# Delta stage of a two-block transformer: who forms the scan inputs and the decay differences, and in what pieces

**Profile.** How to read it: one execution, slowest core, us unless ns; L and a number is a source line. 1 busy time by engine, 2 the same in 40 slices (tenths; PEclk the granted TensorE clock), 3 DMA queues, 4 the chain that set the end, 5 groups by cost and what they waited for, 6 DMA issues and landing times. The chain is left out here.

```text
span 4332.2 us, 54605 instructions
## 1 busy us (share of the span) xinstructions
PE 3899.2 (90%) x20807; PEld 3275.0 (76%) x20807; DVE 2022.4 (47%) x3433; ACT 1901.9 (44%) x3305; POOL 1090.6 (25%) x596
## 2 busy tenths in 40 slices
PE   8989998879959999996788875897999999999998
PEld 6879996757737777875677864897888778888886
DVE  4358774277745222322667667674234232000353
ACT  5248766257746555331454444564224242111232
POOL 0034430010012333220333343213532011212341
PEclk9999998789979999998889897998999999999999
DMA  3743214489954232222221212114643023212342
GB/s 124 257 129 104 54 40 146 169 339 420 421 222 145 91 105 84 90 88 79 55 77 43 77 55 79 55 35 155 220 142 119 31 96 114 83 62 82 129 146 102
DMA packets 337173, 548.38 MB, mean 127 GB/s; under 512 B 117091, under 2 KB 210147, under 8 KB 325859
## 3 DMA queue, kind: packets, MB, share of 16 engines
q1 hardware_dynamic: 318988, 478.76, 33.0%
q10 hardware_dynamic: 10720, 39.85, 2.3%
q0 software_dynamic: 7200, 26.22, 1.6%
HBM read 400.63 MB, written 144.11 MB: 126 GB/s over the span
## 5 line engine op out<-in xcount | busy, mean ns | idle before, releaser
L3391 POOL TENSOR_TENSOR end_w_lo<-end_w_raw,end_w_hi 128x1024 fp32r<-128x1024 f32 x144 | 353.5, 2464 | 837.7 <-ACT end_w_hi L3580 837.6
L3823 PE MATMUL end_ps<-end_xT_hi,end_w_hi 128*128 128x512 f32 (+1 forms) x896 | 345.3, 385 | 4.2 <-DVE end_xT_lo L3420 2.4
L3823 PE MATMUL end_ps<-end_xT_lo,end_w_hi 128*128 128x512 f32 (+1 forms) x896 | 343.3, 383 | 0.0
L3823 PE MATMUL end_ps<-end_xT_hi,end_w_lo 128*128 128x512 f32 (+1 forms) x896 | 343.2, 383 | 0.0
L3580 ACT ACTIVATE end_w_hi<-end_w_raw 128x1024 fp32r<-128x1024 f32 x144 | 150.2, 1056 | 269.3 <-PE end_ps L3823 139.0
L2736 POOL TENSOR_TENSOR mid_w_lo<-mid_w_raw,mid_w_hi 128x1024 fp32r<-128x1024 f32 (+1 forms) x64 | 153.0, 2395 | 406.6 <-ACT mid_w_hi L2924 406.6
L3094 PE MATMUL mid_ps<-mid_w_hi,mid_xT_hi 128*128 128x512 f32 x576 | 229.3, 398 | 1.8 <-DVE mid_xT_lo L2798 1.8
L3552 DVE TENSOR_TENSOR end_rows<-end_rows,end_ps 128x512 f32<-128x512 f32 x44 | 30.3, 688 | 417.5 <-PE end_ps L3823 417.5
L3094 PE MATMUL mid_ps<-mid_w_lo,mid_xT_hi 128*128 128x512 f32 x576 | 224.9, 391 | 0.0
L3094 PE MATMUL mid_ps<-mid_w_hi,mid_xT_lo 128*128 128x512 f32 x576 | 224.9, 390 | 0.0
L3823 PE MATMUL end_ps<-end_w_hi,end_xT_hi 128*128 128x512 f32 x544 | 214.4, 394 | 0.0
(11 more groups left out here) (585 smaller groups left out, 10472.3 us busy)
## 6 DMA issues: line engine op xcount, KB each, us to landing
moe_wgu<-in_w_gate_up SPq DMA_DIRECT2D x34, 2048.0 KB, 11.7
moe_wd<-in_w_down SPq DMA_DIRECT2D x34, 1024.0 KB, 14.1
mid_w_raw<-in_w_in SPq DMA_DIRECT2D x60, 512.0 KB, 3.9
end_w_raw<-in_w_ffn_in SPq DMA_DIRECT2D x88, 256.0 KB, 3.1
end_w_raw<-in_w_ffn_out SPq DMA_DIRECT2D x44, 512.0 KB, 3.6
expert_rows<-moe_out ACTq DMA_DIRECT2D x34, 512.0 KB, 11.4
in_tail<-mid_y SPq DMA_DIRECT2D x56, 256.0 KB, 2.1
qkvT<-mid_conv SPq DMA_DIRECT2D x24, 512.0 KB, 4.5
```

The costliest lines, as they stand in the source:

```text
L3391: pool.tensor_tensor(halves(w_lo, piece), w_raw[:, 2 * q:2 * q + 2], halves(w_hi, piece).bitcast(F32), ALU.subtract).then_inc(w_split, 1)
L3823: ins = pe.matmul(o_, lhsT, rhs, start=(k == 0 and part == 0), stop=(k == KC - 1 and part == 2))
```

**Starting point.**

| What | Value |
|---|---|
| median of 3 runs | 4330.96 us (4327.16 to 4335.42) |
| profiled execution, its own time | 4334.06 us |
| its span | 4332.2 us |
| busy over the span: PE / DVE / ACT / POOL | 90% / 47% / 44% / 25% |
| busy in 2200 to 2300 us, within the delta stage: PE / DVE / ACT / POOL | 88.32 / 66.63 / 45.49 / 33.40 us of 100 |
| granted TensorE clock in that stretch | 0.90 of full speed |

**Reference program.**

```python
g = jnp.cumsum(g.reshape(B, H, N, CHUNK), axis=-1)
diff = g[..., :, None] - g[..., None, :]
decay = jnp.where(tri, jnp.exp(jnp.where(tri, diff, 0.0)), 0.0)
L = jnp.where(strict, jnp.einsum("bhncd,bhnsd->bhncs", k_beta, k) * decay, 0.0)
t_inv = lax.linalg.triangular_solve(eye + L, ..., left_side=True, lower=True, unit_diagonal=True)
u = jnp.einsum("bhncs,bhnsd->bhncd", t_inv, v_beta)
w = jnp.einsum("bhncs,bhnsd->bhncd", t_inv, k_beta * jnp.exp(g)[..., None])
qk = jnp.where(tri, jnp.einsum("bhncd,bhnsd->bhncs", q, k) * decay, 0.0)
q_g = q * jnp.exp(g)[..., None]
k_d = k * jnp.exp(g_last[..., None] - g)[..., None]

def step(S, xs):
    qg_c, kd_c, u_c, w_c, qk_c, dl_c = xs
    v_new = u_c - jnp.einsum("bhcd,bhde->bhce", w_c, S)
    o = jnp.einsum("bhcd,bhde->bhce", qg_c, S) + jnp.einsum("bhcs,bhse->bhce", qk_c, v_new)
    S = S * dl_c[..., None, None] + jnp.einsum("bhcd,bhce->bhde", kd_c, v_new)
    return S, o
```

**Patch.**

`relate` goes: VectorE subtracts the row's own value and clips in one instruction, chunk by chunk (eight instructions of 128x128 for a block where two of 128x512 stood). The mask's sign is turned round to suit. The clips move from positions 28 to 31 to positions 32 to 35, behind the copies of the last level; the exponentials move behind the evictions of the closing products. `kd` is formed by ScalarE, two units at every second position of the scan, and `qg` by GpSimd unit by unit, each as soon as the scan step that read the old one is done; both scan inputs were formed whole, behind the last scan step. The clearing of `inv` follows the queries. Two of the turns and copies of keys and the exponential of the whole rows move forward by one to two positions. The rotary tables get a buffer of their own in place of `diff`.

```diff
-        out.append(FAR * (j < i))
+        out.append(-FAR * (j < i))
...
-        GRAM_AT, TURN_AT, KEEP_AT = (1, 3, 5, 7), (10, 12, 24, 25), (11, 13, 25, 26)
+        GRAM_AT, TURN_AT, KEEP_AT = (1, 3, 5, 7), (10, 12, 22, 24), (11, 13, 23, 25)
-        DECAY_AT, SQUARE_AT, SPREAD_AT, EXP_AT = (2, 4, 6, 8), (10, 12, 14, 16), (28, 29, 30, 31), (32, 33, 34, 35)
+        DECAY_AT, SQUARE_AT, SPREAD_AT = (2, 4, 6, 8), (10, 12, 14, 16), (32, 33, 34, 35)
...
 gpsimd
-                def relate(h, b):
...
-                    pool.tensor_tensor(diff[:, b], rows, cols, ALU.subtract).then_inc(rel_done, 1)
-                def scan_inputs(h):
-                    if h:
-                        pool.wait_ge(sd_done, NI * h)
+                def scan_inputs(h, c):
+                    if c == 0:
+                        pool.wait_ge(tok_done, 4 * (h + 1))
+                        pool.wait_ge(eg_done, h + 1)
                     for d in range(2):
-                        ins = pool.tensor_tensor(kd[:, d * NT:(d + 1) * NT], ktok[:], by(h, E_REST, d), ALU.mult)
-                    ins.then_inc(kd_done, 1)
-                    pool.wait_ge(eg_done, h + 1)
-                    for d in range(2):
-                        ins = pool.tensor_tensor(qg[:, d * NT:(d + 1) * NT], qk[:, h % 2, :, 1], EGB[:, d].rearrange("p (t c) -> p t c", c=P), ALU.mult)
-                    ins.then_inc(qg_done, 1)
+                        t = chunk_at(c, d)
+                        k = d * NT + t
+                        if h:
+                            pool.wait_ge(sd_done, NI * (h - 1) + 2 * c + d + 1)
+                        pool.tensor_tensor(qg[:, k], qk[:, h % 2, t, 1], EGB[:, d, t * P:(t + 1) * P], ALU.mult).then_inc(qg_done, 1)
...
                 for w in range(H):
                     values(w)
                     if w:
                         weigh_z(w - 1)
+                    for c in range(NT):
+                        scan_inputs(w, c)
+                        if w + 1 == H:
+                            if c in (0, 1, 5):
+                                square_rows((0, 1, 5).index(c))
+                            if c in (3, 7):
+                                cross_products(c // 4)
                     if w + 1 < H:
                         clear(w + 1)
-                    else:
-                        square_rows(0)
-                        square_rows(1)
-                        cross_products(0)
-                        square_rows(2)
-                        cross_products(1)
-                    scan_inputs(w)
-                    if w + 2 < H:
-                        for b in range(NB):
-                            relate(w + 2, b)
...
 vector
                 def spread(h, b):
-                    dve.wait_ge(rel_done, NB * h + b + 1)
-                    d = b // (NB // 2)
-                    dve.tensor_scalar(E[:, b, 0], diff[:, b], 0.0, None, ALU.max)
-                    dve.scalar_tensor_tensor(out=E[:, b, 1], in0=diff[:, b], scalar=0.0, op0=ALU.min, op1=ALU.subtract,
-                                             in1=masks[:, d].unsqueeze(1).to_broadcast([P, 4, P])).then_inc(spread_done, 1)
+                    if b == 0:
+                        dve.wait_ge(gb_in, 32 * (h + 1))
+                        dve.wait_ge(vec_in[h % 3], 16 * (h // 3 + 1))
+                    d, t0 = b // 2, b % 2 * 4
+                    for n in range(4):
+                        row, own = GB[:, d, (t0 + n) * P:(t0 + n + 1) * P], vec[:, h % 3, G_, d, t0 + n:t0 + n + 1]
+                        dve.tensor_scalar(E[:, b, 0, n], row, own, 0.0, ALU.subtract, ALU.max)
+                        ins = dve.scalar_tensor_tensor(out=E[:, b, 1, n], in0=row, scalar=own, op0=ALU.subtract, op1=ALU.min, in1=masks[:, d])
+                    ins.then_inc(spread_done, 1)
...
 scalar
+                def rest_keys(h, c):
+                    for d in range(2):
+                        t = chunk_at(c, d)
+                        if h:
+                            act.wait_ge(sd_done, NI * (h - 1) + 2 * c + d + 1)
+                        act.activation(kd[:, d * NT + t], ktok[:, t], ACT.Copy, scale=vec[:, h % 3, E_REST, d, t:t + 1]).then_inc(kd_done, 1)
...
+                        if 2 <= i <= 16 and i % 2 == 0:
+                            rest_keys(w, i // 2 - 1)
...
-                            if i == 23:
+                            if i == 21:
                                 decay_rows(w + 1)
                             if i in KEEP_AT:
                                 keep_tok(w + 1, KEEP_AT.index(i))
-                            if w + 2 < H and i in EXP_AT:
-                                exponents(w + 2, EXP_AT.index(i))
...
                             act.activation(block4(dst, b), bank(uw_bank(2 * b + m)), ACT.Copy).then_inc(uw_copied, 1)
+                        if w + 2 < H:
+                            exponents(w + 2, b)
...
 tensor, scan
-                        if c == 0:
-                            pe.wait_ge(kd_done, h + 1)
-                            pe.wait_ge(qg_done, h + 1)
+                        pe.wait_ge(kd_done, n)
+                        pe.wait_ge(qg_done, n)
                         pe.wait_ge(vn_done, n)
```

More of the change, by code:

```diff
@@ L1297, in delta @@
         E = st.sb("E", [P, NB, 2, 4, P])
-        diff = st.sb("diff", [P, NB, 4, P])
+        row_tables = st.sb("row_tables", [P, 2, 4, P])
         L, inv = (st.sb(n, [P, 2, NI, P]) for n in ("L", "inv"))
@@ L1323, in delta @@
         row_w = L_blocks[:, RH:RH + 2]
-        row_cs, row_sn = (diff[:, m].rearrange("p n c -> p (n c)").rearrange("p (t g n) -> p t g n", g=2, n=N4) for m in range(2))
+        row_cs, row_sn = (row_tables[:, m].rearrange("p n c -> p (n c)").rearrange("p (t g n) -> p t g n", g=2, n=N4) for m in range(2))
         row_sq = g_blocks(GB)[:, 0:RH]
@@ L1345, in delta @@
         eps_set, turned, tok_done, grams, grams_kept = (st.sem(s) for s in ("eps_set", "turned", "tok_done", "grams", "grams_kept"))
-        rel_done, spread_done, exp_done, L_set, zero_set, eg_done = (
-            st.sem(s) for s in ("rel_done", "spread_done", "exp_done", "L_set", "zero_set", "eg_done"))
+        spread_done, exp_done, L_set, zero_set, eg_done = (
+            st.sem(s) for s in ("spread_done", "exp_done", "L_set", "zero_set", "eg_done"))
         lower_out, inv_in = st.sems_of("lower_out", 2), st.sems_of("inv_in", 2)
@@ L1397, in load_qk @@
                     if h >= 2:
-                        sp.wait_ge(qg_done, h - 1)
+                        sp.wait_ge(qg_done, NI * (h - 1))
                     for j, m in ((1, 0), (0, 1)):
@@ L1407, in load_rows @@
                         sp.wait_ge(S_done, NI * (h - 2))
-                        sp.wait_ge(kd_done, h - 2)
+                        sp.wait_ge(kd_done, NI * (h - 2))
                     sp.dma_start(vec[:, h % 3], vectors[h]).then_inc(vec_in[h % 3], 16)
@@ L1411, in load_rows @@
                         sp.wait_ge(eg_done, h)
-                        sp.wait_ge(rel_done, NB * h)
+                        sp.wait_ge(spread_done, NB * h)
                     for d in range(2):
@@ L1458, in load_rows_in @@
                     if t == 0:
-                        sp.wait_ge(qg_done, H - 1)
+                        sp.wait_ge(qg_done, NI * (H - 1))
                     if t == 1:
@@ L1462, in load_rows_in @@
                     if t == 5:
-                        sp.wait_ge(qg_done, H)
-                        sp.wait_ge(kd_done, H)
+                        sp.wait_ge(qg_done, NI * H)
+                        sp.wait_ge(kd_done, NI * H)
                     sp.dma_start(row_x[t], rows_in[t]).then_inc(row_in[t], 16)
@@ L1508, in _ @@
                 pool.memset(eps[:], EPS).then_inc(eps_set, 1)
-                def relate(h, b):
-                    if b == 0:
-                        pool.wait_ge(gb_in, 32 * (h + 1))
-                        pool.wait_ge(vec_in[h % 3], 16 * (h // 3 + 1))
-                    if h:
[L1515 to L1518, removed]
-                    pool.tensor_tensor(diff[:, b], rows, cols, ALU.subtract).then_inc(rel_done, 1)
                 def clear(h):
@@ L1569, in cross_products @@
                     pool.tensor_tensor(row_prod[3], x2, row_table(row_cs, t), ALU.mult).then_inc(row_pb, 1)
-                for b in range(NB):
-                    relate(0, b)
                 clear(0)
-                for b in range(NB):
-                    relate(1, b)
                 for w in range(H):
@@ L1782, in keep_tok @@
                     if h and i == 2:
-                        act.wait_ge(kd_done, h)
+                        act.wait_ge(kd_done, NI * h)
+                    if i == 2 and h:
+                        act.wait_ge(bvk_done, 4 * h)
                     act.wait_ge(turned, 4 * h + i + 1)
@@ L1789, in decay_rows @@
                     if h:
-                        act.wait_ge(qg_done, h)
+                        act.wait_ge(qg_done, NI * h)
```

**Estimate beforehand.** TensorE was taken to be fed by short VectorE steps, a pass's second half hanging on VectorE. Gains of 4.4, 2.9 and 2.5 us less 2.5 and 1 left 6.3 us a pass, about 42 over six to seven: 4289 us, range 4266 to 4316.

**Effect.** The edit saved 1.3% of the run time.

The changed kernel takes 4276.35 us (median of 4, 4271.58 to 4283.04), the kernel before in the same runs 4333.19 us. The ratio is 0.9871, with a 95% interval of 0.9853 to 0.9890: 57 us less by the medians, where 42 had been forecast.

A forecast was written before the change was run, and what follows sets the result against it.

The forecast's parts named there:

- the differences' collision: Delta stage: GpSimd's differences and VectorE's SBUF steps stand in each other's way; removing this gains about 2.5 us a pass.
- The main cause: Behind the last scan step: GpSimd forming keys and queries holds up VectorE's solve steps; TensorE waits 4.37 us for copies.
- The second cause: End of a pass: four clips of 1.1 us precede the copies releasing the closing products; TensorE waits 2.92 us.
- The solve: Triangular solve in each pass: removing GpSimd's block of keys and queries gains 4.4 us a pass.
- The wait of 2.92 us: End of a pass: TensorE's wait behind the clips; moving them gains 2.9 us or somewhat more a pass.
- The clips' stretching of the closing products: End of a pass: clips cut into eight pieces between the last copies cost 2 to 3 us, counted as 2.5.
- ScalarE's extra copies: ScalarE now makes the keys; its extra copies give back 1 us a pass.
- The start: Start of the kernel: forecast, together with the last pass, to roughly balance.
- the last pass: Last per-head pass of the delta stage: forecast, together with the start, to roughly balance.

**Why the prediction was right, and where its sum was off.**

The change made the kernel 57 us faster (ratio 0.9871, 0.9853 to 0.9890); 4289 us was forecast, 4276.35 us measured, inside the range of 4266 to 4316. Both causes that were forecast are shown by runs. The sum left out one term, the clock, and counted another, the differences' collision, that gave nothing; in the total these two partly offset each other.

**The main cause, forecast: GpSimd's block of keys and queries behind the scan kept VectorE's solve from running.** A step of the solve with both inputs in SBUF takes 0.2 us and took up to 2.3 us while GpSimd read SBUF, and the copies that TensorE needs stood behind these steps. Over six passes 168 such steps took 88.4 us before the change and 33.3 us after. A useless GpSimd block of four multiplications in the old place, whose result nothing reads, brought them back to 81.7 us and the kernel to 4321.31 us; memsets in its place, 9.0 us long against 9.7, left the steps at 33.4 us and the kernel at 4281.16 us. Changing the scan inputs alone took 0.66% off the kernel before (28.6 us, half of the gain). The Trainium skill, page "SBUF — State Buffer", section "SBUF: two separate sides", calls the SBUF ports that VectorE and GpSimd share an exclusive lock for a whole instruction, against VectorE instructions with two SBUF inputs only where the GpSimd instruction reads SBUF. The traces agree: 2.23 us for a solve step beside multiplications, 0.19 us beside memsets.

**The second cause, forecast: the clips stood in front of the copies that release the closing products.** Put back in front in the changed kernel, they cost 26 us (ratio 0.9932 against 0.9871). Two kernels with the new scan inputs and with the differences still on GpSimd, one with the old positions and one with the new, lie some 27 us apart by their ratios to the kernel before (0.9934 and 0.9872; 4308.6 and 4278.58 us). That is the other half. In that second pair the exponentials and a few turns and copies move along with the clips; what these are worth by themselves was not tried.

**A term that did not come: the collision of GpSimd's differences (2.5 us a pass).** No row stood behind its size. The solve steps were indeed slowed beside the differences in the kernel before, 18 of them in five passes by 13.9 us in all, or 2.8 us a pass of VectorE's time. But they cease to meet as soon as the scan inputs alone are changed, since the differences then come behind the solve and slow the clips instead; and giving the subtraction back to GpSimd in the changed kernel left the time as it was (4278.58 us, ratio 0.9872). That VectorE subtracts itself is worth nothing measurable; the place of the clips is.

**A term that was put at nothing: the clock.** The forecast added up waits. Before, the granted clock was 0.88 on average in the six passes, and 0.71 in the 16 us behind the wait of 4.37 us for the copies; after, it was 1.00 on average. A turn of four blocks took 1.12 us behind that wait, at 1.2 GHz, and 0.60 us without it, at 2.4 GHz. TensorE's busy time for the same instructions fell by 26.7 us, 4.5 us a pass. The low clock goes with the waits: with the useless multiplications the wait and a clock of 0.92 came back, with the memsets neither did. No run held the waits and changed the clock alone, so what the clock would be worth by itself is open.

**The sum, in TensorE's waits.** A pass became 8.5 us shorter on the mean of six, 4.5 us by shorter work and 4.1 us by shorter waits, where 6.3 us had been forecast from waits alone. The total came near the forecast partly because the missing clock stood against a sum of waits that was too large; to that extent it was luck. The split is a count and not two separate causes: slower work also fills time in which TensorE would have waited.

- The solve was put at 4.4 us, and the waits between level 2's full product and its turn did fall by 4.4 us, to nothing.
- From that turn to the first closing product 2.9 us from a wait and 2.5 us from the collision were forecast, and the waits fell by 3.1 us (4.8 to 1.8 us). The wait of 2.92 us was the shortest of five at that place; their mean was 4.24 us. Measured in time and not in waits, the way from the turn to the first copy of level 3 became 7.5 us shorter (14.06 to 6.57 us): 4.9 us of that is TensorE's work, which no longer runs at the lower clock and of which one turn of the next head's keys moved ahead.
- The clips' stretching of the closing products was put at 2.5 us, and 2.1 us of new waits came there. A block of eight clip instructions took 1.9 us (2.0 estimated).
- ScalarE's extra copies were given 1 us and cost nothing: with the scan inputs changed alone, the scan part took 32.10 us against 32.38 before. In the whole change its waits grew by 1.3 us for another reason, TensorE's new waits for DMAs at the start of four of the six passes, in one 1.52 us for the solved blocks and 1.61 us for the next queries and keys. That these loads start too late for the shorter pass, behind other transfers of the same queue, is read from the program and was not tried.
- The start was to balance and gave 4.9 us; the last pass was to balance and did (124.75 and 124.93 us).

**What to carry to other kernels.**

Where a small VectorE step shows a duration ten times its usual one, look at what GpSimd runs at that moment: the time stands in the step's own duration and not in a wait, so a list of waits names only VectorE. Where a wait is priced, look at the same wait in every pass (here 2.92 to 6.77 us), and at the granted clock behind it: a sum of waits leaves out the time in which TensorE works more slowly. Here it paid to move GpSimd's long instructions that read SBUF to where most VectorE steps read PSUM, cut into pieces, and to give part of them to ScalarE; which of the three did most was not tried. Memsets could stay. And a step that nobody waits for soon belongs behind the copy that releases TensorE, even where it is then cut smaller and costs VectorE more.

**What the runs showed that was not expected.**

- GpSimd's query pieces of 128x128 take 0.46 us each, against 4.68 us for the same work in two instructions, 0.29 us for a sixteenth: half as long again, with no visible cost where they stand.
- About half of what the six passes gained, 26.7 of 51.2 us, is TensorE's own work, done at a higher clock: 0.71 of full speed was granted in the 16 us behind a wait of 4.37 us, and without that wait the same part of a pass was granted 1.00.
